# Expert values by pairs of tiles: six products in a row for each PSUM bank, and four slots for the split activations

### What does this kernel compute?

```python
def one_block(tb):
    ...
    g = jax.nn.softmax(top_s, axis=-1)
    act = jax.nn.gelu(jnp.einsum('thkd,td->thk', expert_u[eidx], tb), approximate=False)
    wts = (g * act.astype(jnp.float32)).astype(tb.dtype)
    return jnp.einsum('thk,thkd->td', wts, expert_v[eidx])
```

### What does the change do?

The products of two neighbouring tiles are interleaved by bank: for each bank, three products of the first tile and three of the second. `twh` and `twl` get four slots instead of two. A pair starts when the parts of both its tiles are there, and reports both tiles as done at its end. ScalarE splits the activations of a pair, then the weights of the same pair, where before it split the activations of tile e and then the weights of tile e + 2. The room for the larger buffers comes from `parts`, whose last three entries now lie in `sel`.

```diff
--- before.py
+++ after.py
@@ -1597,7 +1597,7 @@
         piece_loaded = [ph.sem(f"piece_loaded{r}") for r in range(2)]
         stepped, columns_s, x_done = (ph.sem(n) for n in ("stepped", "columns", "x_done"))
         chain_s = ph.sem("chain")
-        parts = ph.sb("parts", [P, 8, ADA_CHUNK])
+        parts = ph.sb("parts", [P, 5, ADA_CHUNK])
         xh, xl = ph.sb("xh", [P, KT, S], F32R), ph.sb("xl", [P, KT, S], F32R)
         wf = ph.sb("wf", [P, 2, KT, P])
         wh, wl = ph.sb("wh", [P, SLOTS, KT, P], F32R), ph.sb("wl", [P, SLOTS, KT, P], F32R)
@@ -1625,13 +1625,15 @@
                for r in range(2)]
         ain = words[:, 4096:4096 + A_RING * S].rearrange("p (r n) -> p r n", n=S)
         wts = words[:, 6144:6144 + 2 * S].rearrange("p (r n) -> p r n", n=S)
-        twh, twl = ph.sb("twh", [P, 2, S], F32R), ph.sb("twl", [P, 2, S], F32R)
+        twh, twl = ph.sb("twh", [P, 4, S], F32R), ph.sb("twl", [P, 4, S], F32R)
         banks = ph.ps("y", [P, KT, S])
         tables = (first, second)
 
         def part_of(c):
+            if c < 5:
+                return parts[:, c]
             if c < 8:
-                return parts[:, c]
+                return sel[:, c - 5]
             c, h = divmod(c - 8, 2)
             return tables[c][:, 4 * h:4 * h + 4].rearrange("p a n -> p (a n)")
 
@@ -1783,13 +1785,19 @@
                     if GATE_AT < t <= GATE_AT + GATE_TILES:
                         for n in range(2):
                             keep_gates(2 * (t - 1 - GATE_AT) + n)
-                for e in range(P):
+                def weight_highs(e):
                     act.wait_ge(weighted, e + 1)
-                    if e >= 2:
-                        act.wait_ge(projected, SCORE_TILES + e - 1)
-                    nc.scalar.activation(twh[:, e % 2], wts[:, e % 2], ACT.Copy).then_inc(wt_high, 1)
-                    if e + 2 < P:
-                        w_highs(SCORE_TILES + e + 2)
+                    if e >= 4:
+                        act.wait_ge(projected, SCORE_TILES + e // 2 * 2 - 2)
+                    nc.scalar.activation(twh[:, e % 4], wts[:, e % 2], ACT.Copy).then_inc(wt_high, 1)
+
+                weight_highs(0)
+                weight_highs(1)
+                for e in range(2, P, 2):
+                    weight_highs(e)
+                    weight_highs(e + 1)
+                    w_highs(SCORE_TILES + e)
+                    w_highs(SCORE_TILES + e + 1)
 
             @block.tensor
             def _(pe):
@@ -1825,16 +1833,17 @@
                     last.then_inc(crossed, 1)
 
                 def add_values(e, slot, begin=False, end=False):
-                    pe.wait_ge(w_low, e + (SCORE_TILES + 1))
-                    pe.wait_ge(wt_low, e + 1)
-                    r = slot % 2
+                    pe.wait_ge(w_low, e + (SCORE_TILES + 2))
+                    pe.wait_ge(wt_low, e + 2)
                     for k in (2, 3, 4, 5, 6, 7, 0, 1):
                         if begin and k == 0:
                             pe.wait_ge(evicted, SCORE_TILES + BANKS)
-                        nc.tensor.matmul(banks[:, k], wh[:, slot, k], twh[:, r], start=begin, stop=False)
-                        nc.tensor.matmul(banks[:, k], wh[:, slot, k], twl[:, r], start=False, stop=False)
-                        last = nc.tensor.matmul(banks[:, k], wl[:, slot, k], twh[:, r], start=False, stop=end)
-                    last.then_inc(projected, 1)
+                        for n in (slot, slot + 1):
+                            nc.tensor.matmul(banks[:, k], wh[:, n, k], twh[:, n], start=(begin and n == slot), stop=False)
+                            nc.tensor.matmul(banks[:, k], wh[:, n, k], twl[:, n], start=False, stop=False)
+                            last = nc.tensor.matmul(banks[:, k], wl[:, n, k], twh[:, n], start=False,
+                                                    stop=(end and n == slot + 1))
+                    last.then_inc(projected, 2)
 
                 pe.wait_ge(keys_loaded, 16)
                 head(0, True)
@@ -1860,13 +1869,13 @@
 
                 pe.wait_ge(sel_kept, 3)
                 pe.wait_ge(gates_kept, GROUPS + 2)
-                for m in range(SLOTS):
+                for m in range(0, SLOTS, 2):
                     add_values(m, m, begin=(m == 0))
                 with pe.Fori(1, P // SLOTS - 1) as i:
-                    for m in range(SLOTS):
+                    for m in range(0, SLOTS, 2):
                         add_values(SLOTS * i + m, m)
-                for m in range(SLOTS):
-                    add_values(P - SLOTS + m, m, end=(m == SLOTS - 1))
+                for m in range(0, SLOTS, 2):
+                    add_values(P - SLOTS + m, m, end=(m == SLOTS - 2))
                 pe.wait_ge(stepped, 12 * KT)
                 pe.wait_ge(x_done, 1)
                 for c in range(12):
@@ -1947,7 +1956,7 @@
                     if e + 1 < P:
                         weights(e + 1)
                     dve.wait_ge(wt_high, e + 1)
-                    nc.vector.tensor_tensor(twl[:, e % 2], wts[:, e % 2], twh[:, e % 2], ALU.subtract
+                    nc.vector.tensor_tensor(twl[:, e % 4], wts[:, e % 2], twh[:, e % 4], ALU.subtract
                                             ).then_inc(wt_low, 1)
                     if step_at(e) is not None:
                         c, k = divmod(step_at(e), KT)
```

### What did one profiled run look like?

How to read it: one execution, slowest core, us unless ns; L and a number is a source line. 1 busy time by engine, 2 the same in 40 slices (tenths; PEclk the granted TensorE clock), 3 DMA queues, 4 the chain that set the end, 5 groups by cost and what they waited for, 6 DMA issues and landing times. The chain is left out here.

```text
span 4508.1 us, 66311 instructions
## 1 busy us (share of the span) xinstructions
PE 4116.5 (91%) x26030; PEld 3334.6 (74%) x26030; DVE 2515.6 (56%) x4432; ACT 1542.3 (34%) x2098; POOL 1510.3 (34%) x625
## 2 busy tenths in 40 slices
PE   4999997979999999899999969899879987997987
PEld 3777776758888888788888837688758774775866
DVE  5777766568867888266666263356436504433211
ACT  2555543233334444222222213344322213432221
POOL 2333323334443333344444403111124341223432
PEclk9999998989999999999999969899989998998999
DMA  4332327433344555577766402100016421112221
GB/s 149 103 105 94 102 76 262 141 96 127 126 135 167 184 182 183 183 236 235 233 233 214 149 29 80 26 3 3 17 61 224 170 101 62 66 43 72 96 102 57
DMA packets 229574, 555.51 MB, mean 123 GB/s; under 512 B 16712, under 2 KB 101320, under 8 KB 218224
## 3 DMA queue, kind: packets, MB, share of 16 engines
q1 hardware_dynamic: 225904, 527.38, 35.1%
q10 hardware_dynamic: 3456, 25.17, 1.6%
HBM read 472.71 MB, written 79.77 MB: 123 GB/s over the span
## 5 line engine op out<-in xcount | busy, mean ns | idle before, releaser
L1716 POOL TENSOR_TENSOR peer_wl<-peer_wf,peer_wh 128x1024 fp32r<-128x1024 f32 x272 | 704.8, 2592 | 982.4 <-ACT peer_wh L1729 982.4
L1803 PE MATMUL peer_y<-peer_xh,peer_wh 128*128 128x512 f32 x1152 | 455.9, 396 | 30.2 <-DVE peer_xl L1882 30.2
L1729 ACT ACTIVATE peer_wh<-peer_wf 128x1024 fp32r<-128x1024 f32 x272 | 286.3, 1053 | 548.0 <-PE peer_y L1805 518.0
L1805 PE MATMUL peer_y<-peer_xh,peer_wl 128*128 128x512 f32 x1152 | 449.4, 390 | 0.0
L1804 PE MATMUL peer_y<-peer_xl,peer_wh 128*128 128x512 f32 x1152 | 449.4, 390 | 0.0
L1834 PE MATMUL peer_y<-peer_twh,peer_wh 128*128 128x512 f32 x1024 | 405.8, 396 | 11.7 <-DVE peer_twl L1950 11.7
L1835 PE MATMUL peer_y<-peer_twl,peer_wh 128*128 128x512 f32 x1024 | 405.5, 396 | 0.0
L1836 PE MATMUL peer_y<-peer_twh,peer_wl 128*128 128x512 f32 x1024 | 405.4, 396 | 0.0
L2029 POOL TENSOR_TENSOR up_wl<-up_wf,up_wh 128x1024 fp32r<-128x1024 f32 x88 | 212.1, 2410 | 352.6 <-ACT up_wh L2073 352.6
L686 POOL TENSOR_TENSOR br_wl<-br_wf,br_wh 128x1024 fp32r<-128x1024 f32 x80 | 196.7, 2459 | 393.5 <-ACT br_wh L890 393.5
L2055 PE MATMUL up_acc<-up_xh,up_wh 128*128 128x512 f32 x704 | 277.5, 394 | 47.5 <-DVE up_xl L2126 47.5
(11 more groups left out here) (539 smaller groups left out, 8863.9 us busy)
## 6 DMA issues: line engine op xcount, KB each, us to landing
peer_wf<-in_u SPq DMA_DIRECT2D x128, 512.0 KB, 3.5
peer_wf<-in_v SPq DMA_DIRECT2D x128, 512.0 KB, 3.8
up_wf<-in_w_gu SPq DMA_DIRECT2D x88, 512.0 KB, 3.3
br_wf<-in_w_in SPq DMA_DIRECT2D x80, 512.0 KB, 3.5
acts<-peer_aout SPq DMA_DIRECT2D x128, 256.0 KB, 2.0
gates<-peer_gout SPq DMA_DIRECT2D x16, 2048.0 KB, 7.3
peer_gout<-gates SPq DMA_DIRECT2D x32, 1024.0 KB, 7.7
peer_gout<-acts SPq DMA_DIRECT2D x128, 256.0 KB, 5.5
```

Source lines behind the costliest of these rows:

```text
L1716: nc.gpsimd.tensor_tensor(wl[:, t % SLOTS], wf[:, t % 2], wh[:, t % SLOTS], ALU.subtract).then_inc(w_low, 1)
L1729: nc.scalar.activation(wh[:, t % SLOTS], wf[:, t % 2], ACT.Copy).then_inc(w_high, 1)
L1803: nc.tensor.matmul(out, wh[:, slot, k], xh[:, k], start=(k == 0), stop=False)
L1805: last = nc.tensor.matmul(out, wl[:, slot, k], xh[:, k], start=False, stop=(k == KT - 1))
```

### What were the times without the change?

| | us |
|---|---|
| median of 3 runs | 4507.59 (4507.39 to 4516.4) |
| profiled execution, its time | 4509.79 |
| profiled execution, span of the trace | 4508.1 |
| TensorE products busy | 4116.5 (91%) |
| DVE busy | 2515.6 (56%) |
| ScalarE busy | 1542.3 (34%) |
| GpSimd busy | 1510.3 (34%) |
| value stage, first to last product | 1872.9 to 2592.6 |

### What was expected?

It took late feeding through the DVE's order and SyncE's transfers as the bound: 3.2 us and 1.4 us late per two pairs, 31 groups x 4.6 = 143 us, no bank gain, giving 4650 us, between 4550 and 4740.

### Did it help?

The edit cost 4.8% of the run time.

The changed kernel took 4725.68 us (median of 4 runs, 4723.72 to 4732.36) against 4507.49 us (4506.21 to 4516.4); ratio 1.0482, 95% interval 1.0464 to 1.0500. It is slower by 218 us.

A forecast was written before the change was run, and what follows sets the result against it.

The forecast's parts named there:

- 6 ns of each product: Value stage on TensorE: if the bank change explained 396 against 390 ns, at most 18 us over 3,072 products would come back.
- The direction and the place of the wait: Value stage: slower, chance 0.85; TensorE waits for the DVE's low part behind a product whose transfers SyncE issues late.
- the DVE's order: Value stage: DVE forms the next pair's first product before the low part of this pair's second tile, 3.2 us late.
- 143 us: Value stage: total loss, 31 groups of four tiles at 4.6 us each, with nothing gained from banks.
- 3.2 us in the pair with gates: Value stage, each second pair: low part ready after 14.4 us where 11.2 us is allowed.
- 1.4 in the other: Value stage, pairs loading only activations behind a full queue: put at 0 to 2.8 us late, 1.4 on average.
- 14.4 us: Value stage, pair with gates: 4.9 + 0.4 + 7.7 = 13.0 us until gates land, then product and low part, 0.69 each.
- 4.9: Value stage: activation copy to end of the weights' low part, 4.29 us before, with one more copy of 0.63 in front.
- 8.1: Value stage: from that low part's end to the product's start, 0.4 us to issue the gates and 7.7 to land.
- 0.69 us for the product: DVE, value stage: product of the next pair's first tile takes 0.69 us, as does the low part after it.

### Why the kernel became slower, and what of the prediction held

**The main cause.** To work in pairs, the change makes the split values of a pair only when the pair two before has ended, and behind the split activations of the same pair. SyncE, whose loads are in one fixed order, holds back the activations and gates of the next pair until the low part of these values is made. So the transfers are issued about one pair later than before, relative to their use, and a loop closes: product of activations and gates, split copy, values' copy, low part of the values, transfers, next product. It takes 29.4 us for four tiles on average over the stage, where the kernel before took 22.5: 32 x 6.9 = 221 us. With the activations and gates issued two tiles earlier and nothing else altered, the changed kernel took 4508.7 us, a ratio of 1.000 to the kernel before: moving that one issue brings back all of the loss.

**Six products in a row gain nothing.** The prediction took as upper bound that 6 ns of each product, the difference between a stage with 24 in a row and this one, might come back, 18 us, and did not count on it. In the run with the earlier transfers, where nothing waits behind the start of the stage, six in a row stayed 233 ns apart and the kernel at the old time. So the change had nothing to win on TensorE.

**The direction and the place of the wait were right.** The prediction traced the order of the queues: transfers for the next product issued too late, that product standing on the DVE ahead of a low part that TensorE needs, worst in each second pair, which loads gates. The trace shows that wait, on that releaser, once for four tiles.

**The mechanism was right only in part.** The prediction put the bound on the DVE's order. With the low part moved ahead of the product the kernel still took 4717.0 us; TensorE then waited for GpSimd's low part of the values instead. The step that it missed is that the product also releases ScalarE, which stands before the values' copies, which release the next transfers: a loop that does not need TensorE at all. With TensorE's code wholly that of before, the kernel still took 4717.5 us.

**The sizes.** The prediction forecast 143 us and 218 were measured. It held pairs on TensorE to be 11.2 us apart and added 3.2 us in the pair with gates and 1.4 in the other, 4.6 for four tiles. In the stretch 2309.71 to 2339.08 the starts of pairs lie 13.2 and 16.2 us apart, so it was 5.0 and 2.0, 7.0 together. Three things make the difference.

- For the pair with gates the prediction counted 14.4 us from the first split copy to TensorE's start; it was 16.3 (2322.75 to 2339.08). The copy of the second tile, taken as following at once, waited for its own product, so that GpSimd's low part ended after 6.1 us, not 4.9.
- The product started 8.9 us after that, not 8.1: the prediction counted the landing of the gates, and the activations issued behind them landed last.
- For the other pair it had no chain, only a guess of 1.4 us. In the loop, the activations of the second tile come 4.4 us behind those of the first (2342.11 against 2337.73), behind more values and 1 MB for the modulation, and everything for the other pair starts from there.

One term held by luck. The prediction took 0.69 us for the product from a row that has that time only for the low part. In the kernel before, the product of that tile took 2.90 us:

```profile
2118.62 2.90 DVE L1941 TENSOR_TENSOR peer_gout<-peer_gout 128x512 f32<-128x512 f32 x1
```

It took 0.69 in the changed kernel only because it came so late that GpSimd's operation was over.

**The slow products are not a cost of their own here.** Behind its wait of 5.8 us TensorE ran seven products at 1.2 GHz and the pair took about 13.0 us (2309.71 to 2322.7) in place of 11.2. But the next pair started when the DVE's low part came (2322.13), and that stood behind a product that waited for a transfer (2321.52). At the full clock, by an estimate from these rows, TensorE would have waited there about 1.8 us instead of 0.2. So TensorE's 70 us of extra busy time and its 151 us of idle time are both filled by the same loop. No run held the clock up with the feeding late, so this is read from the trace and not tested.

### What carries over to other kernels?

When a change makes two items one unit of work, walk through every queue with a fixed order and ask which wait now stands before the issue of the transfers; a wait that was met two items ahead can become one that is never met in time. Before buying a longer run of products to one bank, look at the distance of their starts within and across banks: if it is the same (233 ns in both here), a longer run has nothing to win. And when a long chain is cut in one place, look for the next chain through the same late transfers: with only ScalarE's copies in another order the kernel took 4749.8 us in place of 4725.7, with the issue moved 4508.7.

### What did the runs show of the hardware?

A DVE operation with two inputs, 128x512, took 0.69 us alone and 2.60 to 2.90 us when it met a GpSimd operation with two inputs (2.3 to 2.6 us). With ScalarE's copies of the values put ahead of those of the activations, product and low part, 0.69 us each before that, took 2.60 and 2.83. The Trainium skill (SBUF — State Buffer, the section "SBUF: two separate sides") says that the port pair that the two share is "an **exclusive lock**, not a bandwidth split"; the trace agrees, since the product that began 0.29 us after GpSimd's operation (2314.97, 2.34 us) ended 0.55 us after it. That is also why the DVE's busy time in the stage fell, from 423 to 224 us, while the kernel became slower: its product took 0.69 us on average (mean 692 ns) where it had taken 2.20, since it waited for data and then ran alone.

Waits of TensorE of 3.4 to 6.0 us were followed by products 427 ns apart at a granted clock of 0.50, six to fourteen of them, and the next ones 233 ns apart. For 512 columns the Trainium skill (TensorE: Matmul & The Clock Gate, the section "Wait — 56ns, not 53.3ns?") gives N / 1.2 GHz, 426.7 ns, at the low level, which the trace has, and 215.7 ns at the high one. Here, with a weight load before each product, the score stage stood at 227 ns and the value stage at 233, whatever the order by bank; 215.7 was not seen. What makes the 6 ns between the two stages was not found; the number of products in a row, three or six, is not it.
